# Modulation units and the seventh weight unit in the feed-forwards of a four-layer model

## What was changed

The 20 modulation units of a layer of block 1 are spread over the groups 3 to 19 instead of 3 to 21 (counted from 0): groups 8, 14 and 19 have two, the last two groups have none. Block 2's feed-forward (`g == 2`) is as before. Second, ScalarE and VectorE split the seventh weight unit (unit 6, group 0's way down) at the end of group 0; before, they did so in group 1, behind its convolution. The order of the split units in the ring is the same but for the modulation units between them.

```diff
+    @classmethod
+    def fed_by(cls, j, groups):
+
+        return cls.fed_ahead(j, groups) if j else 6
+
     @staticmethod
     def fed_ahead(j, groups):
...
         n = len(self.ROWS[g])
-        if j < 3:
+        end = FF_GROUPS if g == 2 else FF_GROUPS - 2
+        if j < 3 or j >= end:
             return range(j == 1)
-        return range(1 + n * (j - 3) // (FF_GROUPS - 3), 1 + n * (j - 2) // (FF_GROUPS - 3))
+        return range(1 + n * (j - 3) // (end - 3), 1 + n * (j - 2) // (end - 3))
...
                     act.activation(SG[n], CG[n], Sigmoid).then_inc(*f.mark("sig"))
-                    high_to(s0 + ORDER.fed_ahead(j, groups))
+                    high_to(s0 + ORDER.fed_by(j, groups))
...
                 if conv is not None:
-                    low_to(s0 + ORDER.fed_ahead(j, groups))
+                    low_to(s0 + ORDER.fed_by(j, groups))
                     row(j)
```

## What the kernel has to compute

```python
def conv_glu(h, w_up, conv_w, conv_b, w_down):
    up = h @ w_up
    up_pad = jnp.pad(up, ((0, 0), (CONV_WIDTH - 1, 0), (0, 0)))
    c = conv_b
    for j in range(CONV_WIDTH):
        c = c + conv_w[j] * up_pad[:, j:j + seq]
    gate, val = _split(c, (D_FF, D_FF))
    return (jax.nn.silu(gate) * val) @ w_down

# block 1, each layer
u = rms_norm(h, norm_ffn_g[layer])
h = h + conv_glu(u, w_up[layer], conv_w[layer], conv_b[layer], w_down[layer])
...
# block 2, each layer
mod = (silu(c) @ ada_w[layer] + ada_b[layer])[:, None, :]
```

## Baseline

| | |
|---|---|
| median of 3 runs | 2369.23 us (2366.64 to 2370.68) |
| profiled execution, its own time | 2361.86 us |
| span of its instructions | 2360.4 us, mean granted clock 0.960 |
| busy: TensorE, VectorE, ScalarE | 2206.9, 1683.8, 1253.7 us |
| chain that ended last | PE 82%, DVE 12%, ACT 4%, issue 2%, DMA 1% |
| bytes moved | 429.52 MB, mean 182 GB/s |

### Its profile

How to read it: one execution, slowest core, us unless ns; L and a number is a source line. 1 busy time by engine, 2 the same in 40 slices (tenths; PEclk the granted TensorE clock), 3 DMA queues, 4 the chain that set the end, 5 groups by cost and what they waited for, 6 DMA issues and landing times.

```text
span 2360.4 us, 44488 instructions
## 1 busy us (share of the span) xinstructions
PE 2206.9 (93%) x18655; PEld 2036.3 (86%) x18655; DVE 1683.8 (71%) x2525; ACT 1253.7 (53%) x1858; POOL 0.2 (0%) x4
## 2 busy tenths in 40 slices
PE   7889989999898999899989989999989999999998
PEld 7589888899888998889989989999987888877776
DVE  6558957788675797768877668885666454477886
ACT  5245536566554454547665356765345344366665
POOL 0000000000000000000000000000000000000000
PEclk9999989999899999889989999998989999999999
DMA  5524333477521443437764328984305555588995
GB/s 215 189 96 144 130 108 134 163 248 246 175 91 64 145 138 113 131 115 258 247 220 137 127 95 302 326 281 145 125 1 179 195 181 177 177 298 319 329 326 190
DMA packets 119353, 429.52 MB, mean 182 GB/s; under 512 B 13424, under 2 KB 16240, under 8 KB 119024
## 3 DMA queue, kind: packets, MB, share of 16 engines
q1 hardware_dynamic: 116736, 424.43, 52.4%
q10 hardware_dynamic: 2416, 2.24, 0.3%
HBM read 425.57 MB, written 1.05 MB: 181 GB/s over the span
## 4 chain that ended last, share of the span: by engine, by line
PE 82%; DVE 12%; ACT 4%; issue 2%; DMA 1%; ACTq 0%; DVEq 0%; SPq 0%
PE bank L847 80%; DVE arena L2368 4%; DVE w_low L2336 3%; ACT w_high L1786 1%; DVE arena L2377 1%; DVE y_mix L2368 1%; ACT arena L2066 1%; PE bank L1669 1%; DVE arena L2387 0%; PE bank L995 0%; DVE arena L2380 0%; DMA ring<-in_weights 0%; DVE arena L2372 0%; ACT arena L1792 0%; DVE u_low L2368 0%
## 5 line engine op out<-in xcount | busy, mean ns | idle before, releaser
L2336 DVE TENSOR_TENSOR w_low<-ring,w_high 128x1024 fp32r<-128x1024 f32 x702 | 828.3, 1219 | 99.7 <-ACT w_high L1786 99.7
L847 PE MATMUL bank<-u_high,w_high 128*128 128x256 f32 x2592 | 749.0, 289 | 36.1 <-DVE u_low L2368 24.9
L1786 ACT ACTIVATE w_high<-ring 128x1024 fp32r<-128x1024 f32 x702 | 705.5, 1052 | 104.1 <-PE bank L847 92.8
L847 PE MATMUL bank<-u_low,w_high 128*128 128x256 f32 x2592 | 740.5, 286 | 0.0
L847 PE MATMUL bank<-u_high,w_low 128*128 128x256 f32 x2592 | 739.8, 285 | 0.0
L847 PEld LDWEIGHTS bank<-u_high,w_high 128*128 128x128 f32 x2592 | 504.1, 194 | 48.2 <-issue 31.3
L847 PEld LDWEIGHTS bank<-u_low,w_high 128*128 128x128 f32 x2592 | 504.4, 195 | 0.1
L847 PEld LDWEIGHTS bank<-u_high,w_low 128*128 128x128 f32 x2592 | 502.9, 194 | 0.0
L847 PE MATMUL bank<-arena 64*64 64x64 f32 (+5 forms) x4456 | 228.7, 246 | 34.8 <-DVE arena L2380 13.6
L847 PEld LDWEIGHTS bank<-arena 64*64 64x64 f32 (+2 forms) x4456 | 200.7, 150 | 58.9 <-issue 34.0
L847 PE MATMUL bank<-w_high,u_high 128*128 128x256 f32 (+1 forms) x480 | 165.3, 344 | 0.0
(11 more groups left out here) (307 smaller groups left out, 3104.8 us busy)
## 6 DMA issues: line engine op xcount, KB each, us to landing
ring<-in_weights SPq DMA_DIRECT2D x539, 512.0 KB, 4.6
ring<-in_moe SPq DMA_DIRECT2D x264, 512.0 KB, 5.2
const<-in_const SPq DMA_DIRECT2D x1, 2619.0 KB, 16.6
out<-x_res ACTq DMA_DIRECT2D x2, 512.0 KB, 3.0
x_res<-in_x SPq DMA_DIRECT2D x1, 512.0 KB, 5.3
x_res<-in_x ACTq DMA_DIRECT2D x1, 512.0 KB, 5.8
const<-in_par ACTq DMA_DIRECT2D x1, 334.0 KB, 2.7
params<-in_par ACTq DMA_DIRECT2D x1, 247.0 KB, 10.5
```

The source lines that it names most:

```text
L847: return pe.matmul(out, lhsT, rhs, start=start, stop=stop, skip_group_check=loose)
L1786: act.activation(WH[:, ORDER.slot[cut], :], weights("s", cut), Copy).then_inc(s_hi, 1)
L2336: dve.tensor_tensor(WL[:, b, :], weights("s", cut), WH[:, b, :].bitcast(f32), SUB).then_inc(s_lo, 1)
```

## Timing with the edit

Faster: a run takes 0.87% less time than it did.

The changed kernel takes 2349.19 us as the median of 6 runs (2338.03 to 2352.83), the kernel before beside it 2368.6 us (2366.27 to 2372.36, 6 runs). The ratio is 0.9913, with a 95% interval of 0.9892 to 0.9935: 20.6 us less, between 15.4 and 25.6.

The account below looks back on a forecast made before the run. The prediction took TensorE's 72 matmuls per group to set the pace in block 1's feed-forwards, with waits at start and end. It summed 2 + 10 + 2 - 1 = 13 us less: 2356 us, range 2349 to 2363.

Parts of the forecast that it names:

- TensorE's 5 us of idleness ahead of the sums of squares go: End of block 1's feed-forwards: sums start at about 619.3 instead of 624.42; 5 us per layer, 10 us in all.
- The clock stays high for a part of the sums: Sums of squares, 7.00 us at half clock: without the gap, part runs at high clock; 1 us per layer, 2 in all.
- The early split of the seventh unit: Feed-forward start: the 3.39 us wait shrinks but the eighth unit makes a new one; 1 us per layer, 2 in all.
- The groups with two modulation units: Three groups per layer hold two products, 1.15 us more VectorE work, and five ring units instead of four; costs 1 us.
- The rival: Ring can't bring five units; six double groups each stall TensorE over 2 us, about 2370 us; within 0.2% 0.07, slower 0.04.
- its 2376 us: The ring stalls TensorE in the double groups and the early split only moves its wait: 2376 us; slower had 0.04.

Follow-up runs that it names:

- filled early wait: Changed kernel plus 15 unread TensorE matmuls behind group 0's way down in block 1's feed-forwards: 2345.91 us, ratio 0.9921 against the kernel before.
- filled end: Kernel before plus 40 unread TensorE matmuls behind each feed-forward of block 1, ahead of the sums: 2361.04 us, ratio 0.9984.

## Afterwards

### Why the gain was larger than forecast

The main cause of the gain is the end of block 1's two feed-forwards. There the modulation units had kept ScalarE and VectorE busy around TensorE's last unit, so that the squares for the next norm came late and TensorE's sums of them ran at half clock. With them moved ahead, the stretch from TensorE's last unit to the next stage fell from 18.46 to 10.22 us and from 19.08 to 11.65 us, 15.7 us in all, and with the modulation units moved alone, by 15.6 us in all. Two things make it up, and filling TensorE's idle time in the kernel before with matmuls that nobody reads separates them: that alone cut the stretch by 3.26 and 3.18 us, by the clock, 6.4 us in all. The other 9.2 us are the idleness itself.

Step by step, as the forecast put it:

- *TensorE's 5 us of idleness ahead of the sums of squares go, 10 us in the two layers.* Right in mechanism and nearly in size. TensorE waited 5.04 and 5.12 us for the squares and waits for neither now. The two layers gave 9.2 us, since layer 1 gave back about 0.9 us: VectorE splits three weight units ahead of the short chain of the norm, and TensorE's wait for that chain grew from 0.89 to 1.77 us.
- *The clock stays high for a part of the sums, 1 us per layer.* This step failed, in size: the forecast's 2 us in all were 6.4. The sums took 7.0 us at a granted clock of 0.50 before and 3.7 us at 1.00 after, in both layers, in full and not for a part, since they follow TensorE's last unit without a gap and that unit runs at 1.00. The profile before allowed an estimate near this: half of 7.0 us is 3.5. Counting a third of the gain was caution for which the profile gave no reason. The page "TensorE: Matmul & The Clock Gate" of the Trainium skill says in its part on the clock gate that "the default state is throttled, and activity releases the throttle"; the trace agrees, with 0.50 behind 5 us of idleness and 1.00 where 40 matmuls filled it.
- *The early split of the seventh unit brings 1 us of its 3.39 us per layer, since the eighth unit makes a new wait.* The new wait came as said, 1.95 to 1.99 us. What it is worth stays open between nothing and some 3 us in all. With the split alone the kernel took 2364.71 against 2365.12 us, a ratio between 0.9988 and 1.0010. By the profiles of all variants a feed-forward is about 2 us shorter with it where the clock had fallen behind the old wait of 3.3 to 3.4 us, as it did in five of six cases, and 0.7 us longer where it had held. In the profiles of the two kernels the split gave 0.7 us in both layers together, since in layer 0 the clock held behind the old wait and fell to 0.61 behind the new one.
- *The groups with two modulation units cost 1 us.* They cost nothing that shows: VectorE made the second product in the 1.22 us in which it had waited, the ring brought 292 GB/s where it had brought 253, and TensorE waited for nothing between 460 and 619 us. The rival, that the ring would fall behind and stall TensorE in each of the six double groups, did not come about. Its 2370 us are the 13 us taken back; its 2376 us do not follow from its terms, as without the 2 us of the early split it would be about 2372 us.

With the terms as measured the sum is 15.7 us from the end and 0.7 to 3 us from the start, 16 to 19 us; the runs gave 20.6 us, between 15.4 and 25.6. Of what the forecast's 13 us lacked, 4.4 us are the clock in the sums. For what lies beyond 19 us no run shows a term; scatter can account for it, as the kernel before, which took 2368.6 us in the 6 runs beside the changed kernel, took 2365.12 us in 23 others. Against those the changed kernel's 2349.19 us is 15.9 us less.

The times scatter by more than the forecast's small terms. With the modulation units moved alone the kernel took 2352.34 us, 11.4 us less than in the 23 runs (7.1 to 15.6), though its stretches show all 15.6 us at the end; in its profile the two feed-forwards were 3.3 us longer than in the kernel before, in layer 0 by half clock behind the wait for the seventh unit, in spite of a faster pace of the matmuls, and in layer 1 by a slower pace. The two halves by time, 11.4 us and 0.2 us for the split alone, stand against 15.9 us for both together by the same 23 runs. The intervals are wide enough for that difference, and these runs do not settle whether there is more in it.

### What to carry to other kernels

Where TensorE idles and then runs a chain of small matmuls on the critical path, the idle time can cost twice, here 5 us of waiting and 3.2 us of half clock in each layer. So look up the granted clock of the matmuls behind the gap; if it is half there and the gap closes, count the difference to full clock as part of the gain, in full. Side work that shares ScalarE and VectorE belongs where those engines wait for TensorE, not beside TensorE's last matmuls, where the next norm waits for them. Moving one late operation ahead in an in-order queue can hand much of its wait to the next one in the queue, here 1.95 to 1.99 of 3.39 us, so read the next one's place before counting the gain.

### What the runs showed of the hardware

The clock does not follow from the length of a wait alone. Behind the same wait of 3.3 to 3.4 us for the seventh unit it stayed at 1.00 once and was at 0.50 five times, and the changed kernel's shorter waits of 1.95 to 1.99 us were followed by 0.61 and 0.57 over the next 3.7 and 3.8 us. Filling most of a wait with matmuls that nobody reads kept it up: 1.00 in both layers behind the filled early wait, 1.00 and 0.96 over the sums behind the filled end. Forty such matmuls made the kernel before 3.8 us faster (1.2 to 6.4), though they add 4.95 us of work per layer.

The granted clock does not tell all of TensorE's pace either. At 1.00 the same code made 845 matmuls in 100 us in some feed-forwards and 854 to 855 in others, about 2 us in a feed-forward of 190; no run here shows what sets it.
